# First gate and weight split in another order, at the start of the feed-forward part of a two-layer hybrid block

## The diff under test

In the first pass of `up` of each layer, ScalarE issues `split_hi` of the fifth up tile before `first_gate` instead of after it, and VectorE issues `split_lo` of that tile before `first_product` instead of after it. The waits of each operation and all else stay as they are.

```diff
                     def up(i, first=False):
                         if first:
+                            split_hi(nb + 4)
                             first_gate(l, sp_)
-                            split_hi(nb + 4)
                         for j in range(4):
                             if not first:
                                 split_hi(nb + j + 1, i * 4)
@@
                         if first:
+                            split_lo(nb + 4)
                             first_product(l, sp_)
-                            split_lo(nb + 4)
                         for j in range(4):
                             if not first:
                                 split_lo(nb + j + 1, i * 4)
```

## The computation

```python
def adaln(h, w, shift, scale):
    return rmsnorm(h, w) * (1 + scale) + shift

def swiglu(h, w1, w3, w2):
    return (jax.nn.silu(h @ w1) * (h @ w3)) @ w2

    # in hybrid_layer, for the latent tokens (xs) and, in layer 0, for the context too
    xs = xs + g1x * mix_x
    xs = xs + g2x * swiglu(adaln(xs, norm2_w, sh2x, sc2x), w1, w3, w2)
```

## Baseline

| | |
|---|---|
| median of 3 runs | 1622.88 us (1621.76 to 1625.15) |
| the profiled execution | 1625.15 us, span 1623.3 us |
| TensorE busy | 1555.6 us, 96% of the span |
| VectorE busy | 871.6 us, 54% |
| ScalarE busy | 589.7 us, 36% |
| mean granted TensorE clock | 0.991 |
| chain that ended last | 84% TensorE, 9% VectorE, 5% ScalarE |

### Its profile

One profiled execution on the slowest core, in us unless ns is written; L12 is line 12 of the kernel. 1 busy time (PEld: TensorE's weight loads), 2 busy tenths in 40 slices (PEclk: granted clock), 3 DMA queues, 4 the chain that ended last, 5 costly groups with the idle time before them and its releaser, 6 DMA issues.

```text
span 1623.3 us, 22386 instructions
## 1 busy us (share of the span) xinstructions
PE 1555.6 (96%) x9110; PEld 1406.4 (87%) x9110; DVE 871.6 (54%) x1182; ACT 589.7 (36%) x896; POOL 155.6 (10%) x156
## 2 busy tenths in 40 slices
PE   6999878999999999999999999997899999999999
PEld 4899757799999999999999998986788788888887
DVE  4687775545765554455544368456556433333333
ACT  6634544543622112222112245354555422222223
POOL 0321153011000000000000023014201000000000
PEclk9999999999999999999999999999999999999999
DMA  9555100012453333333331123220013233333322
GB/s 369 170 183 179 40 1 1 1 53 65 130 156 129 130 120 113 130 117 121 125 130 55 49 78 86 66 66 1 1 38 93 84 98 91 92 102 91 91 87 82
DMA packets 203581, 154.76 MB, mean 95 GB/s; under 512 B 8612, under 2 KB 189676, under 8 KB 203372
## 3 DMA queue, kind: packets, MB, share of 16 engines
q1 hardware_dynamic: 202060, 148.85, 29.6%
q10 hardware_dynamic: 1440, 4.78, 0.8%
HBM read 151.52 MB, written 2.10 MB: 95 GB/s over the span
## 4 chain that ended last, share of the span: by engine, by line
PE 84%; DVE 9%; ACT 5%; issue 2%; POOL 0%; DMA 0%; SPq 0%; DVEq 0%; ACTq 0%
PE banks L1763 68%; PE banks L1881 6%; PE banks L2031 1%; PE banks L1998 1%; PE banks L1907 1%; PE banks L1975 1%; DVE w_lo L1209 1%; DVE mod_sum L1234 1%; DVE neg_max L1569 1%; PE banks L2012 1%; DVE nrm L1311 1%; DVE h_lo L1305 1%; PE banks L1976 1%; ACT nrm L871 1%; PE banks L1715 1%
## 5 line engine op out<-in xcount | busy, mean ns | idle before, releaser
L1209 DVE TENSOR_TENSOR w_lo<-raw,w_hi 128x1056 fp32r<-128x1056 f32 x184 | 245.4, 1334 | 298.1 <-ACT w_hi L818 297.3
L1763 PE MATMUL banks<-h_hi,w_hi 128*128 128x384 f32 (+3 forms) x1296 | 387.0, 357 | 9.7 <-DVE h_lo L1305 4.3
L1763 PE MATMUL banks<-h_lo,w_hi 128*128 128x384 f32 (+3 forms) x1296 | 383.0, 354 | 0.0
L1763 PE MATMUL banks<-h_hi,w_lo 128*128 128x384 f32 (+3 forms) x1296 | 382.8, 354 | 0.0
L818 ACT ACTIVATE w_hi<-raw 128x1056 fp32r<-128x1056 f32 x184 | 198.5, 1079 | 249.6 <-PE banks L1763 227.1
L1763 PEld LDWEIGHTS banks<-h_hi,w_hi 128*128 128x128 f32 x1296 | 236.2, 189 | 38.8 <-DVE h_lo L1305 9.5
L1763 PEld LDWEIGHTS banks<-h_hi,w_lo 128*128 128x128 f32 x1296 | 238.1, 189 | 16.8
L1763 PEld LDWEIGHTS banks<-h_lo,w_hi 128*128 128x128 f32 x1296 | 237.8, 189 | 15.8
L1763 PE MATMUL banks<-g_hi,w_hi 128*128 128x384 f32 (+1 forms) x528 | 160.0, 357 | 0.0
L1763 PE MATMUL banks<-g_hi,w_lo 128*128 128x384 f32 (+1 forms) x528 | 159.1, 355 | 0.0
L1234 DVE SCALAR_TENSOR_TENSOR mod_sum<-mod_ring,cond,mod_sum 128x1024 f32<-128x1024 f32 x126 | 158.1, 1296 | 1.4
(11 more groups left out here) (209 smaller groups left out, 1925.7 us busy)
## 6 DMA issues: line engine op xcount, KB each, us to landing
raw<-in_w_dram SPq DMA_DIRECT2D x120, 512.0 KB, 4.0
mod_ring<-in_w_mod_dram SPq DMA_DIRECT2D x96, 512.0 KB, 5.0
raw<-in_w_in_dram SPq DMA_DIRECT2D x32, 512.0 KB, 4.6
raw<-in_w_out_dram SPq DMA_DIRECT2D x16, 512.0 KB, 4.2
raw<-in_w_dram SPq DMA_DIRECT2D x16, 384.0 KB, 3.4
x_in<-in_x_dram ACTq DMA_DIRECT2D x4, 512.0 KB, 7.9
out_dram<-x_out SPq DMA_DIRECT2D x8, 256.0 KB, 2.3
inv_n<-in_count_dram ACTq DMA_DIRECT2D x4, 400.0 KB, 3.0
```

Of the source, the lines that this page charges most:

```text
L1209: dve.tensor_tensor(w_lo[n % 2][:, :], raw[n % 4][:, :], as_f32(w_hi[n % 2][:, :]), ALU.subtract).then_inc(lo_ready, 1)
L1763: ins = pe.matmul(to(p, a, b), ws[:, w], xs(k, a, b), start=(first and q == 0), stop=(last and q == 2))
```

## Measured

Run time went up by 0.66%.

| | before | after |
|---|---|---|
| median | 1622.88 us (1621.76 to 1625.15) | 1633.49 us (1632.81 to 1638.29) |
| the profiled execution, its span | 1625.15 us, 1623.3 us | 1635.75 us, 1633.9 us |
| mean granted TensorE clock in it | 0.991 | 0.984 |
| TensorE busy in it | 1555.6 us | 1563.0 us |

The changed kernel is slower by 10.6 us, ratio 1.0066 (95% interval 1.0052 to 1.0081). TensorE executes the same instructions, and yet its busy time is 7.4 us longer: some of its matmuls took longer. The medians are of five executions each. Over all 26 executions of the changed kernel on record the median is 1634.3 us, from 1629.40 to 1638.29 us.

The account below looks back on a forecast made before the run. TensorE was taken to bound the kernel, one matmul line through both feed-forward parts. Losses of 3.5 us in layer 0 and 2.6 us in layer 1 summed to +6.1 us: 1629.0 us, range 1626.5 to 1631.0.

Parts of the forecast that it names:

- the split could hardly start earlier: Fifth tile's weight split on ScalarE: no gain in layer 0, a start 0.1 us earlier in layer 1.
- The delay of the fifth tile: First up pass: fifth tile at about 435.9 for 432.40 in layer 0, 1272.6 for 1269.95 in layer 1; 3.5 and 2.6 us lost.
- tiles behind the fifth lose nothing of their own: Later up tiles keep their slack: ScalarE idles 5.5 us and VectorE waits too before the next eviction.
- the two delays: Fifth tile's later start, 3.5 us in layer 0 and 2.6 us in layer 1, summed to +6.1 us.
- The table load: ScalarE, between w_hi and the first gate's silu: 1.28 us in each layer, no longer hidden in ScalarE's idle time.

## Looking back

### Why the path was forecast well and the size was not

The prediction said slower by 6.1 us, 1629.0; measured were 10.6 us, 1633.49, above its range, which ended at 1631.0.

**The main cause.** TensorE is what the end hangs on, and its fifth up tile writes the bank pair that the third tile filled. That pair is emptied by a silu on ScalarE, which stands behind the write of g_hi, the product of VectorE, and the first gate with its table load of 1.28 us. Before, that load and the gate ran while ScalarE would have waited for the third tile's end anyhow. With the split ahead of them they start only after that end, and the split, table load, gate, product, g_hi and evicting silu run one after another ahead of the fifth tile. TensorE finishes the fourth tile meanwhile and then waits 3.37 us in layer 0 and 3.12 us in layer 1, where it had waited 0 and 0.58 us. Behind these two waits it was granted half its clock for some microseconds. The later start of the fifth tile cost 3.54 and 2.67 us, the slow matmuls 1.47 and 2.78 us. With the silu that empties the pair moved ahead of the gate, and the split, gate and load left late, the kernel took about 2 us more than before in place of 10.6. With only ScalarE's split moved ahead of the gate the ratio was 1.0068, that of the whole change (1.0066).

**That the split could hardly start earlier: right.** It is released by the third tile's end. The prediction gave a gain of 0 and 0.1 us. Counted from the start of the same group of matmuls in each kernel (the 60 in layer 0, the 216 in layer 1), the split starts after 25.55 us in layer 0, where it was 25.53, and after 67.55 us in layer 1, where it was 67.50. Nothing was gained in either layer.

**The delay of the fifth tile: right.** Forecast 3.5 and 2.6 us, from the durations of the table load, silu, product, g_hi and evicting silu; measured 3.54 and 2.67 us.

**That tiles behind the fifth lose nothing of their own, since ScalarE and VectorE have slack there: right.** With TensorE kept busy in the waits, the stretches behind the fifth tile were 560.34 and 321.25 us, against 560.31 and 321.24 before.

**The step that failed: the sum was taken to be the two delays.** The prediction's sum was the later start of the fifth tile in the two layers, 6.1 us, and held no term for what TensorE does after it has stood still. Up to each wait TensorE's granted clock was 1.00; behind it the mean granted clock was 0.53 for 3.4 us in layer 0 and 0.51 for 6.2 us in layer 1, the lower of its two levels, and a pair of matmuls of 384 columns took 0.84 us in place of 0.51. That cost 1.47 and 2.78 us, 4.25 us together, and 6.21 + 4.25 = 10.46 us, against 10.6 us measured. The Trainium skill, page "TensorE: Matmul & The Clock Gate", section "Part 1: The HAM clock gate", says that a gate passes 1.2 or 2.4 GHz to the array by how busy TensorE has lately been; this trace agrees, with 0.51 and 0.53 behind the two waits and 1.00 once TensorE had been busy again.

That the idle time does it, and not the late split or the raw load beside it, was shown by filling the waits with 18 and 12 matmuls that serve nothing: the fifth tiles started just as late, the granted clock stayed at 1.00, and the kernel took about 6.3 us more than before in place of 10.6. That is close to the prediction's sum of 6.1, though its interval, 4.1 to 8.6 us, is wide; in its profile the four stretches are 6.28 us longer than before, and the 4.25 us are gone from them.

**What the profile before could have told.** It has such a case. These are two rows of its timeline in layer 1's mixer, and then its busy times by stretch:

```profile
1168.68 1.43 PE L2048 MATMUL banks<-tab,gn_r 128*128 128x128 f32 x8 [1.90 <-DVE gn_r L1610]
...
1170.76 1.92 PE L1975 MATMUL banks<-k_T,q_T 128*128 128x512 f32 x2
```

```profile
1110.00:1168.00 58.00, 50.25 (x395) 42.39 (x393) 34.37 (x78) 29.88 (x64) 20.55 (x21) 1.00 0.00 1
1168.00:1174.00 6.00, 5.32 (x25) 4.15 (x26) 2.36 (x5) 1.26 (x4) 0.00 (x0) 0.72 0.00 0
1174.00:1180.00 6.00, 6.00 (x44) 5.07 (x43) 3.21 (x7) 5.12 (x9) 0.00 (x0) 1.00 0.00 0
```

TensorE waits 1.90 us and the granted clock of those 6 us is 0.72; two matmuls of 512 columns take 1.92 us, where in the changed kernel's execution the same two, behind the same wait of 1.90 us, took 1.02:

```profile
1176.96 1.02 PE L1975 MATMUL banks<-k_T,q_T 128*128 128x512 f32 x2
```

So the rows before the change showed that such a fall can follow a wait, though not how long it would last. A forecast of new waits of 3 us on TensorE could have held a second term, or a wider range upward.

**The table load.** It was taken at its own 1.28 us, and in the new place the silu starts at 433.67, 0.02 us after the load's end. The Trainium skill, page "ScalarE: Activation LUTs", section "What ACT_TABLE_LOAD costs", gives 1283 ns for the load and about 1380 ns more for a drain. The load agrees with this trace, 1.28 us; the drain shows nowhere here, neither ahead of the load, which starts 0.02 us after w_hi ends, nor behind it, and the measurement decides.

What stays open: with only VectorE's w_lo moved ahead of the product the ratio was 1.0047, about 7.6 us (4.9 to 10.4), while the four stretches of its profiled execution explain 5.8 us. It was not found how much its other executions lost to the clock in layer 1. All the stretches, and the 4.25 us with them, are each read from one execution.

### What to carry to other kernels

An operation that waits for a late event also holds back everything behind it in its engine's order; put the work that is ready, a table load above all, into the time ahead of that event, and ask of each reordered engine which buffer or bank it frees for the engine at the bound. When a change opens a wait of microseconds on TensorE, count it and then a possible stretch at half the clock behind it, here 4.25 us on top of 6.21. To part the two, fill the wait with matmuls that serve nothing and read the granted clock.

### What the runs showed of the hardware that was not expected

- The clock's fall does not go by the length of the wait alone. Behind 3.37 us the lower level held for about 3.2 us of matmuls, behind 3.12 us for about 6.1 us (estimates from 0.53 over 3.40 us and 0.51 over 6.20 us). With only VectorE's w_lo moved it fell in layer 0, where the wait was 2.09 us, and did not in layer 1, where it was 2.33 us.
- The same wait can end either way. All six profiled executions have the wait of 1.90 us in layer 1's mixer. In three of them (the kernel before, the filled waits, only VectorE's w_lo moved) the granted clock was 0.72 over the 6 us around it, and the stretch from layer 0's end to layer 1's anchor took 207.25 to 207.41 us; in the other three it was 1.00, and the stretch took 205.66 to 205.77 us.
- It need not fall during the wait. In the changed kernel the granted clock was already 0.97 and 0.89 over the two waits; with only VectorE's w_lo moved it was 1.00 over the wait of layer 0, and TensorE went on at full length (0.51 us for a pair of 384 columns at 436.36) and slowed a microsecond later (0.84 us at 437.68).
- So stretches that the change does not touch moved by one or two microseconds between the two profiles: the -1.6 us in layer 1's mixer is such a fall that came before and not after. The +1.7 us ahead of layer 0's feed-forward part go with a lower clock in the first 28 us (0.94 after, 1.00 before), but were not traced to it.
